# Hybrid encoder block on 8 cores: twelve units instead of ten opened in the head, cut unit by unit, and gate columns finished one at a time

## The chip, the cores and the metric

One Trainium2 chip, all 8 of its cores. Each core computes 1024 of the 8192 tokens (four cores for each of two sequences) and needs 32 tokens ahead of its own as a halo. No core talks to another. The metric is the device time of the slowest core, in microseconds (us).

## The reference, cut to what matters

```
ada = (silu(c) @ w_ada + b_ada).reshape(B, 3, 3, D)     # D = 2048: shift, scale, gate
h = x
n = modulate(rms_norm(h, g_ffn1), ada[:,0,0], ada[:,0,1])
h = h + 0.5 * ada[:,0,2] * swiglu(n, w1_in, w1_out)     # w1_in (2048, 2*5632)
n = modulate(rms_norm(h, g_mix), ada[:,1,0], ada[:,1,1])
... conformer and pooling branches, gates, w_out ...
h = h + 0.5 * ada[:,2,2] * swiglu(n, w2_in, w2_out)
return rms_norm(h, g_final)
```

Here swiglu(n) is (silu(n @ W_h) * (n @ W_u)) @ w_out. The change touches only what comes before and in the first swiglu.

## The kernel before, in words

Activations lie transposed, features on the 128 partitions and tokens along the rows. A core has T = 1056 tokens, in three blocks of 352 (TB3). hT holds the residual in float32, 16 chunks of 128 features; nT the normalised, modulated input in bf16, 16 chunks; U is a work area of 12544 words per partition that several buffers share: the products Bp (words 0 to 8448), two norm buffers Btn (8448 to 10560) and the sum of squares Bacc (10560 to 11616).

**The ring.** All weights are float32 in HBM and are cast to bf16 by transfers that GpSimd's queue issues (fill_slot, L314, the issue at L322) into a ring of NSLOT = 10 slots of 512 KB. Slots are used in turn, and a fill waits until the readers of the fill ten places ahead are done. Everything is issued in one program order per engine (S.add), and waits follow from the buffers read and written.

**The head** (ffn1_head, L898). Shift and scale of the first sub-layer come from w_ada, 32 tiles a0 to a31, each one slot and 16 matmuls of one column (ada_mm, L365). Two tiles give one chunk: VectorE finishes its columns (ada_cols, L373), multiplies a later chunk of hT by the rms factor (x_scale), and ScalarE writes the chunk of nT (x_mod). PE would idle meanwhile, so units are opened early. A unit u is 128 columns of W_h and of W_u, 96 matmuls for all 16 chunks and three blocks. It is cut into four parts over the chunks (KCUTS: 0 to 4, 4 to 7, 7 to 11, 11 to 16), so that a part can run as soon as its chunks exist. HEAD_ORDER writes down by hand the order of tiles (a5) and parts (u3.1 is part 1 of unit 3); it is the order of the fills and of PE's work. A part ends in PSUM; ScalarE copies part 0 to a float32 place of the unit (park, L884), VectorE adds parts 1 and 2 to it, and in the last part adds, has ScalarE take the silu, and multiplies into Bp (fin). Ten units park: 0 to 3 in the words of Bp, 4 to 9 in chunks 0 to 11 of hT, of which nT already exists. While the head runs, PSUM bank 7 is kept for the adaLN columns, so parts go through seven banks.

**After the head.** SyncE loads cbc, the conditioning vector spread over the partitions (1 MB), into Btn (L962), and reloads x into hT in four transfers (x_reload, L914), since hT has been scaled and parked over. Then ffn (L487) runs the 44 units in three thirds, 16, 16 and 12: in each, whole units (pair_mm, two slots each), then 16 w_out tiles (ffn_out_mm, 48 matmuls or fewer each), whose result is multiplied by the gate column ghT and added to hT. Between these, tick() (L352) takes the next item of a queue: first make_sbc, silu of cbc, then 112 items, each a 512 KB tile of w_adaD that VectorE multiplies by silu(c) and sums to one adaLN column (ada_item_dve, L380). Items 0 to 15 are the gate of the first sub-layer, and at item 15 all 16 gate columns are finished at once (ada_fin_b(0)). How many ticks a unit gets is set at L499:

```
if q > q_first:
    tick()
    tick()
    if q0 == 0 or q % 2 == 0 and q0 == 32 or q % 4 == 0 and q0 == 16:
        tick()
```

The first unit after the head gets one tick, behind its matmuls, and each w_out tile of the first two thirds one ahead of its fill. So in the first third there are 16 ticks in units 10 to 15, and item 15 comes at the first w_out tile; in the second third 36 ticks in the units.

Of the kernel before, what the change touches and what calls it, by code (L numbers as in the profile page):

```python
# [8 lines left out]
ALU = mybir.AluOpType  # L9
# [15 lines left out]
C_BADA = 16  # L25
# [21 lines left out]

NSLOT = 10
SLOT_E = 2048
UW = 12544  # L50

NHEAD = 10
KCUTS = ((0, 4), (4, 7), (7, 11), (11, 16))
HEAD_ORDER = (
# [6 lines left out]
).split()  # L61

class Sched:
# [89 lines left out]
def build_nc():  # L153
# [21 lines left out]
    with es:  # L175
# [7 lines left out]
        pp = sb("pp_sb", [P, NPP], F32)  # L183
        adaT = sb("adaT", [P, 144], F32)
        gsT = sb("gsT", [P, 48], F32)
        ghT = sb("ghT", [P, 48], F32)
# [33 lines left out]
        Bpp = Buf(None, "pp", 0, NPP, 4)  # L220
        Bada = Buf(None, "ada", 0, 144, 4)
        Bgs = Buf(None, "gs", 0, 48, 4)
        Bgh = Buf(None, "gh", 0, 48, 4)
# [171 lines left out]
        def ada_fin_b(s):  # L395
# [5 lines left out]
            op_ts(ghT[:, s * 16:(s + 1) * 16], adaT[:, s * 48 + 32:s * 48 + 48], fac, None, ALU.mult, None,  # L401
                  [Bada.r(0, s * 48 + 32, s * 48 + 48)], [Bgh.r(0, s * 16, (s + 1) * 16)])

        def sq_acc(d, a, b, first):
            acc = Bacc.ap3[:, 0, a:b]
            if first:
                op_act(acc, hT[:, d, a:b], AF.Square, [Bh.r(d, a, b)], [Bacc.r(0, a, b)])
                return
            op_act(nT[:, d, a:b], hT[:, d, a:b], AF.Square, [Bh.r(d, a, b)], [Bn.r(d, a, b)])
            op_tt(acc, acc, nT[:, d, a:b], ALU.add, [Bacc.r(0, a, b), Bn.r(d, a, b)], [Bacc.r(0, a, b)])  # L410
# [76 lines left out]
        def ffn(s, wi, wo, tbs, head, last):  # L487
            for (q0, q1) in ((0, 16), (16, 32), (32, NH)):
                q = q0
                if q0 == 0:  # L490
                    q = head()
                    q_first = q
                while q < q1:
                    sh = fill_kc(wi(q, 0))
                    su = fill_kc(wi(q, 1))
                    if q > q_first:
                        tick()
                        tick()
                        if q0 == 0 or q % 2 == 0 and q0 == 32 or q % 4 == 0 and q0 == 16:  # L499
                            tick()  # L500
                    ffn_evict(q - q0, pair_mm(sh, su, tbs, False), tbs)
                    if q == q_first:
                        tick()
                    q += 1
                kn = q1 - q0
                if q1 < NH:
                    for d in range(KC):
                        tick()
                        sl = fill_slot([(wo[d][:, q0:q1, :], kn, P, 0)])
                        ffn_out_mm(s, d, sl, kn, tbs)  # L510
                else:
                    last(lambda d: fill_slot([(wo[d][:, q0:q1, :], kn, P, 0)]), kn)
# [369 lines left out]
        rms_stats(TB3)  # L882

        def park(u, hu):  # L884
            if u < 4:
                return uview(2112 * u + T * hu, 1, T, F32)
            c = 2 * (u - 4) + hu
            return Buf(hT[:, c:c + 1, :], "h", c * T * 4, T, 4)

        def head_fill(item):  # L890
            if item[0] == "a":
                return fill_kc(w_ada[int(item[1:])])
            u, p = (int(v) for v in item[1:].split("."))
            k0, k1 = KCUTS[p]
            n = k1 - k0
            return fill_slot([(w1_head[u][:, 2 * P * k0:2 * P * k1], 1, 2 * P * n, 0)])

        def ffn1_head():  # L898
            late = []
            LASTP = len(KCUTS) - 1  # L900

            def run_late(keep):
                while len(late) > keep:
                    late.pop(0)()

            def x_scale(kc):
                op_tt(hT[:, kc, :], hT[:, kc, :], rs[:], ALU.mult, [Bh.r(kc), Brs.r(0)], [Bh.r(kc)])

            def x_mod(kc):
                op_act(nT[:, kc, :], hT[:, kc, :], AF.Identity,  # L910
                       [Bh.r(kc), Bgs.r(0, kc, kc + 1), Bada.r(0, kc, kc + 1)], [Bn.r(kc)],
                       bias=adaT[:, kc:kc + 1], scale=gsT[:, kc:kc + 1])

            def x_reload(c0, c1, key):  # L914
                S.add("sp", lambda e: e.dma_start(
                    out=hT[:, c0:c1, :], in_=xT[c0 * P:c1 * P, :].rearrange("(k p) t -> p k t", p=P)),
                    writes=[Bh.rr(c0, c1)], dma=("xr", key))

            for kc in range(4):
                x_scale(kc)  # L920
            for item in HEAD_ORDER:
                sl = head_fill(item)
                if item[0] == "a":
                    i = int(item[1:])
                    ada_mm(16 * (i % 2) + i // 2, sl)
                    if i % 2 == 1:
                        ada_cols(i // 2)
                        if i // 2 + 4 < KC:
                            x_scale(i // 2 + 4)
                        x_mod(i // 2)  # L930
                    continue
                u, p = (int(v) for v in item[1:].split("."))
                k0, k1 = KCUTS[p]
                n = k1 - k0
                pk = [park(u, hu) for hu in range(2)]
                for (x, y) in TB3:
                    w = y - x
                    ti = tctr[0] % 4
                    for hu in range(2):
                        sv = slot_view(sl, n, P, hu * n * P)  # L940
                        bk = new_bank()
                        for kc in range(k0, k1):
                            op_mm(psum[bk][:, 0:w], sv[:, kc - k0, :], nT[:, kc, x:y], kc == k0, kc == k1 - 1,
                                  reads=[slot_r(sl), Bn.r(kc, x, y)], writes=[psr(bk)])
                        pa, pr = pk[hu].ap3[:, 0, x:y], pk[hu].r(0, x, y)
                        if p == 0:
                            op_act(pa, psum[bk][:, 0:w], AF.Copy, [psr(bk)], [pr])
                        elif p < LASTP or hu == 1:
                            op_tt(pa, psum[bk][:, 0:w], pa, ALU.add, [psr(bk), pr], [pr])
                        else:  # L950
                            tctr[0] += 1
                            op_tt(tmp[:, ti, 0:w], psum[bk][:, 0:w], pa, ALU.add, [psr(bk), pr], [Btmp.r(ti, 0, w)])
                            op_act(tmp[:, ti, 0:w], tmp[:, ti, 0:w], AF.Silu, [Btmp.r(ti, 0, w)], [Btmp.r(ti, 0, w)])
                    if p == LASTP:
                        def fin(u=u, x=x, y=y, w=w, ti=ti, pa=pa, pr=pr):
                            op_tt(Bp.ap3[:, u, x:y], tmp[:, ti, 0:w], pa, ALU.mult, [Btmp.r(ti, 0, w), pr], [Bp.r(u, x, y)])
                        late.append(fin)
                        run_late(1)
            run_late(0)
            nbanks[0] = 8  # L960
            cb = Btn.ap3.rearrange("p a b -> p (a b)")[:, 0:D]
            S.add("sp", lambda e: e.dma_start(out=cb, in_=cbc), writes=[Btn.rr(0, 2)], dma="cb")  # L962
            for i in range(0, KC, 4):
                x_reload(i, i + 4, i)

            def make_sbc():
                op_act(sbc, cb, AF.Silu, [Btn.rr(0, 2)], [SBC_R])

            tickq.append(make_sbc)
            for t in range(112):  # L970
                def item(t=t):
                    ada_item_dve(t)
                    if t == 15:
                        ada_fin_b(0)
                    elif t == 63:
                        ada_fin_a(1)
                        ada_fin_b(1)
                    elif t == 111:
                        ada_fin_a(2)
                        ada_fin_b(2)  # L980
                tickq.append(item)
            return NHEAD

# [160 lines left out]
def _prep_inputs(inp):  # L1144
    x = np.asarray(inp["x"], dtype=np.float32)
    c = np.asarray(inp["c"], dtype=np.float32)
# [17 lines left out]
    w1t = tile_cols(inp["w1_in"])  # L1164
    w1h = np.empty((NHEAD, P, 2 * D), dtype=np.float32)
    for u in range(NHEAD):
        for (k0, k1) in KCUTS:
            n = (k1 - k0) * P
            w1h[u, :, 2 * P * k0:2 * P * k0 + n] = w1t[u][:, k0:k1].reshape(P, n)
            w1h[u, :, 2 * P * k0 + n:2 * P * k1] = w1t[NH + u][:, k0:k1].reshape(P, n)  # L1170
# [72 lines left out]
```

How the kernel before makes its waits and increments, by code:

```python
        def run_engine(ename, eng):  # L1102
            ops = S.ops[ename]
            for i, op in enumerate(ops):
                for (key, val) in op["waits"]:
                    if key[0] == "e":
                        eng.wait_ge(sem_e[key[1]], S.msnum[key[1]][val])
                    else:
                        eng.wait_ge(dma_sems[key[1]], val)
                ins = op["emit"](eng)
                if op["dma"] is not None:
                    ins.then_inc(dma_sems[op["dma"]], 16)
                elif op["ms"]:
                    ins.then_inc(sem_e[ename], 1)
# [18 lines left out]
            @block.sync  # L1133
            def _(e):
                run_engine("sp", e)
                e.wait_ge(sem_o, n_out)
```

## Time and profile before

| | us |
|---|---|
| median of 3 runs | 2600.87 |
| lowest and highest of them | 2597.87, 2666.51 |
| the profiled execution | 2596.2 |
| its span, slowest core (core 3) | 2594.6 |
| spans of the 8 cores | 2586.4 to 2594.6 |

The page divides the span into 40 slices of 65 us and gives each engine's busy share in tenths. PE is TensorE, PEld its weight loads, DVE VectorE, ACT ScalarE, POOL GpSimd and SP SyncE. A granted clock of 1.00 is 2.4 GHz, 0.50 is 1.2 GHz. L275 is the helper that issues all matmuls, L285 all activations, L289 and L300 VectorE's operations and L322 the fills, so rows are told apart by the tiles written and read: ps<-scb,ring are adaLN tiles, ps<-nT,ring parts and units, ps<-U,ring w_out tiles.

### The profile page before, as it was taken

What the parts mean: (1) busy time and instruction counts of PE and PEld (TensorE: products, weight loads), DVE (VectorE), ACT (ScalarE), POOL (GpSimd) and SP (SyncE); (2) the same over time, 40 slices, a digit from 0 to 9 for tenths busy, and PEclk for the clock granted to TensorE, in tenths of its full rate; (3) what the DMA queues carried; (4) which work ended last, traced back from release to release, by engine and by line L of the source; (5) the groups of instructions that cost most, each with busy time, mean ns of one, the idle gap of its engine ahead of it and who ended that gap; (6) DMA issues with size and microseconds to landing.
All of it is one profiled execution on the core that took longest, in us unless ns stands there. A gap on an engine that the chain in (4) does not pass through costs nothing.

```text
span 2594.6 us, 38158 instructions; the slowest of 8 cores (2586.4 to 2594.6 us)
## 1 busy us (share of the span) xinstructions
PE 2499.8 (96%) x14726; PEld 1405.4 (54%) x14726; DVE 1023.2 (39%) x1487; ACT 429.3 (17%) x772; POOL 336.9 (13%) x605
## 2 busy tenths in 40 slices
PE   1999999999999999999999999999999999999997
PEld 0566666666666666677544444444444444444445
DVE  5467555444454546646832224610021100211026
ACT  3422000100000012523511111510000000000013
POOL 1220111111111110000111100000000000000034
PEclk9999999999999999999999999999999999999999
DMA  9999999899998984843385452454444445444435
GB/s 232 159 165 197 193 171 154 148 159 159 162 154 139 166 153 99 183 89 70 68 188 94 77 108 47 82 98 80 71 80 79 73 74 82 75 73 81 68 63 167
DMA packets 103888, 310.05 MB, mean 119 GB/s; under 512 B 11808, under 2 KB 26528, under 8 KB 103584
## 3 DMA queue, kind: packets, MB, share of 16 engines
q0 software_dynamic: 79024, 260.12, 60.9%
q1 hardware_dynamic: 24688, 47.50, 5.6%
q8 instruction: 121, 1.98, 0.3%
q14 instruction: 55, 0.45, 0.1%
HBM read 546.09 MB, written 16.78 MB: 217 GB/s over the span
## 4 chain that ended last, share of the span: by engine, by line
PE 91%; DMA 5%; ACT 1%; DVE 1%; issue 1%; POOL 0%; DVEq 0%; SPq 0%; ACTq 0%; POOLq 0%
PE ps L275 91%; DMA ring<-w_head 2%; DMA ring<-w_ada 1%; ACT nT L285 1%; DMA hT<-xT 1%; DMA ring<-w_out 1%; DVE U L289 1%; DVE rs L306 0%; DVE hT L300 0%; ACT L285 0%; POOL ring L322 0%; ACT rs L285 0%; DVE rs L289 0%; SPq L337 0%; ACTq L1107 0%
## 5 line engine op out<-in xcount | busy, mean ns | idle before, releaser
L275 PE MATMUL ps<-nT,ring 128*128 128x352 bf16 (+3 forms) x9344 | 1650.3, 339 | 15.0 <-DMA ring<-w_head 8.2
L275 PEld LDWEIGHTS ps<-nT,ring 128*128 128x128 bf16 x9344 | 914.0, 98 | 737.9 <-issue 22.5
L275 PE MATMUL ps<-U,ring 128*128 128x352 bf16 (+3 forms) x4480 | 794.7, 339 | 3.1 <-DMA ring<-w_out 3.1
L275 PEld LDWEIGHTS ps<-U,ring 128*128 128x128 bf16 x4480 | 435.9, 98 | 355.9 <-issue 5.0
L285 ACT ACTIVATE tmp<-ps 128x512 f32<-128x512 f32 (+1 forms) x268 | 142.7, 535 | 1708.8 <-PE ps L275 1678.4
L289 DVE TENSOR_TENSOR U<-tmp,ps 128x352 bf16<-128x352 f32 (+1 forms) x190 | 113.1, 598 | 769.0 <-PE ps L275 759.1
L300 DVE SCALAR_TENSOR_TENSOR hT<-ps,ghT,hT 128x352 f32<-128x352 f32 (+3 forms) x288 | 182.8, 636 | 355.7 <-PE ps L275 355.7
L322 POOL DMA_DIRECT2D ring<-w_in x212 | 112.5, 532 | 1189.8 <-PE ps L275 1175.4
L385 DVE SCALAR_TENSOR_TENSOR ring<-ring,rs 128x2048 bf16<-128x2048 bf16 x112 | 253.0, 2286 | 13.6 <-DMA ring<-w_adaD 13.6
L322 POOL DMA_DIRECT2D ring<-w_out x118 | 62.8, 533 | 507.0 <-PE ps L275 498.0
L285 ACT ACTIVATE nT<-hT 128x512 bf16<-128x512 f32 (+4 forms) x138 | 79.1, 582 | 183.7 <-DVE hT L300 174.0
L300 DVE SCALAR_TENSOR_TENSOR tmp<-ps,pp_sb,tmp 128x512 f32<-128x512 f32 x54 | 40.5, 751 | 172.9 <-ACT tmp L285 156.2
L322 POOL DMA_DIRECT2D ring<-w_adaD x112 | 59.3, 533 | 259.9 <-PE ps L275 191.2
L289 DVE TENSOR_TENSOR U<-U,nT 128x352 f32<-128x352 f32 (+2 forms) x90 | 63.3, 703 | 73.0 <-ACT nT L285 70.8
L285 ACT ACTIVATE nT<-U,adaT,gsT 128x512 bf16<-128x512 f32 (+2 forms) x64 | 49.5, 814 | 24.6 <-DVE U L289 24.6
L289 DVE TENSOR_TENSOR hT<-ps,hT 128x352 f32<-128x352 f32 x90 | 44.3, 522 | 17.0 <-ACT hT L285 8.1
L275 PE MATMUL ps<-U,ones32D 128*128 128x352 f32 (+2 forms) x20 | 9.8, 608 | 42.7 <-DVE U L289 41.8
L289 DVE TENSOR_TENSOR U<-hT,rs 128x512 f32<-128x512 f32 (+2 forms) x64 | 43.6, 698 | 6.9 <-ACT nT L285 6.3
L289 DVE TENSOR_TENSOR U<-id,U 128x1152 bf16<-128x1152 bf16 x32 | 41.3, 1352 | 0.0
L289 DVE TENSOR_TENSOR hT<-hT,rs 128x1056 f32<-128x1056 f32 (+1 forms) x32 | 38.7, 1236 | 0.9
L306 DVE RECIPROCAL rs<-rs 128x352 f32<-128x352 f32 (+4 forms) x12 | 29.0, 2438 | 16.0 <-ACT rs L285 16.0
L285 ACT ACTIVATE nT<-hT,adaT,gsT 128x1056 bf16<-128x1056 f32 x16 | 20.3, 1267 | 85.4 <-DVE gsT L300 85.4
(67 smaller groups left out, 592.3 us busy)
## 6 DMA issues: line engine op xcount, KB each, us to landing
ring<-w_in POOLq DMA_DIRECT2D x212, 512.0 KB, 6.6
ring<-w_adaD POOLq DMA_DIRECT2D x112, 512.0 KB, 9.9
ring<-w_out POOLq DMA_DIRECT2D x80, 512.0 KB, 5.5
hT<-xT SPq DMA_DIRECT2D x8, 2112.0 KB, 23.6
ring<-w_ada POOLq DMA_DIRECT2D x32, 512.0 KB, 18.5
ring<-w_out POOLq DMA_DIRECT2D x38, 384.0 KB, 6.1
hscr<-hT SPq DMA_DIRECT2D x16, 512.0 KB, 12.9
hT<-hscr SPq DMA_DIRECT2D x16, 512.0 KB, 13.2
```

The lines of the kernel that those rows point to most:

```text
L275: e.matmul(o, l, r, start=st, stop=sp, skip_group_check=sk),
L285: return e.activation(o, i, f, **kw)
L289: S.add(eng, lambda e, o=out_ap, a=in0, b=in1, p=op: e.tensor_tensor(o, a, b, p), reads=reads, writes=writes)
L300: e.scalar_tensor_tensor(o, a, s, b, p0, p1), reads=reads, writes=writes)
L306: S.add("dve", lambda e, o=out_ap, i=in_ap: e.reciprocal(o, i), reads=reads, writes=writes)
L322: S.add("pool", lambda e, o=dst, i=src: e.dma_start(out=o, in_=i, max_dma_last_dim=8192), reads=first_rd, writes=[(("ring", s), eoff * 2, ...
L385: e.scalar_tensor_tensor(o, a, 1.0, b, ALU.mult, ALU.mult, accum_out=acc),
```

## The change

Twelve units are opened in the head instead of ten. Units 4 and 5 park in words 8448 to 12672 of U, that is in Btn, Bacc and the words behind it (UW grows by 128 words), units 6 to 11 in chunks 0 to 11 of hT. Units 0 to 2 are cut at chunks 3, 6 and 10, the others at 4, 7 and 11 as before. The order is written anew: u0.0 stands directly behind a5. The first whole unit is 12, so units 12 to 15 hold 10 ticks instead of 16; in the second third the units get 44 ticks instead of 36. Each of the 16 gate columns of the first sub-layer is finished at its own item.

```diff
--- before.py
+++ after.py
@@ -47,17 +47,20 @@
 
 NSLOT = 10
 SLOT_E = 2048
-UW = 12544
-
-NHEAD = 10
-KCUTS = ((0, 4), (4, 7), (7, 11), (11, 16))
+UW = 12672
+
+NHEAD = 12
+NPARK = 6
+CUTS_A = ((0, 3), (3, 6), (6, 10), (10, 16))
+CUTS_B = ((0, 4), (4, 7), (7, 11), (11, 16))
+KCUTS = [CUTS_A] * 3 + [CUTS_B] * 9
 HEAD_ORDER = (
-    "a0 a1 a2 a3 a4 a5 a6 a7 u0.0 u1.0 a8 u2.0 a9 u3.0 "
-    "a10 u4.0 a11 u5.0 u6.0 a12 a13 u0.1 u1.1 a14 u2.1 u3.1 a15 u7.0 "
-    "a16 u4.1 u5.1 a17 u6.1 u7.1 a18 a19 u8.0 u8.1 a20 a21 u0.2 u1.2 "
-    "a22 u2.2 a23 u9.0 a24 u9.1 u3.2 a25 u4.2 a26 u5.2 a27 u6.2 u7.2 "
-    "a28 u8.2 a29 u9.2 a30 a31 u0.3 u1.3 u2.3 u3.3 u4.3 u5.3 u6.3 u7.3 "
-    "u8.3 u9.3 "
+    "a0 a1 a2 a3 a4 a5 u0.0 a6 u2.0 u1.0 a7 u3.0 a8 u4.0 "
+    "u5.0 a9 a10 u6.0 a11 u8.0 u0.1 u2.1 a12 u1.1 a13 u7.0 u4.1 a14 "
+    "a15 u6.1 u3.1 u9.0 a16 u9.1 a17 u5.1 a18 u7.1 a19 u10.0 u8.1 u0.2 "
+    "a20 a21 u10.1 u1.2 u2.2 a22 a23 u8.2 a24 u4.2 a25 u3.2 u11.0 a26 "
+    "u11.1 u7.2 a27 a28 u5.2 u6.2 u10.2 a29 u9.2 a30 a31 u11.2 u0.3 u1.3 "
+    "u2.3 u3.3 u4.3 u5.3 u6.3 u7.3 u8.3 u9.3 u10.3 u11.3 "
 ).split()
 
 class Sched:
@@ -401,6 +404,12 @@
             op_ts(ghT[:, s * 16:(s + 1) * 16], adaT[:, s * 48 + 32:s * 48 + 48], fac, None, ALU.mult, None,
                   [Bada.r(0, s * 48 + 32, s * 48 + 48)], [Bgh.r(0, s * 16, (s + 1) * 16)])
 
+        def ada_gate0(d):
+            op_tt(adaT[:, 32 + d:33 + d], adaT[:, 32 + d:33 + d], pp[:, C_BADA + 32 + d:C_BADA + 33 + d], ALU.add,
+                  [Bada.r(0, 32 + d, 33 + d), Bpp.r(0, C_BADA + 32 + d, C_BADA + 33 + d)], [Bada.r(0, 32 + d, 33 + d)])
+            op_ts(ghT[:, d:d + 1], adaT[:, 32 + d:33 + d], 0.5, None, ALU.mult, None,
+                  [Bada.r(0, 32 + d, 33 + d)], [Bgh.r(0, d, d + 1)])
+
         def sq_acc(d, a, b, first):
             acc = Bacc.ap3[:, 0, a:b]
             if first:
@@ -496,7 +505,7 @@
                     if q > q_first:
                         tick()
                         tick()
-                        if q0 == 0 or q % 2 == 0 and q0 == 32 or q % 4 == 0 and q0 == 16:
+                        if q0 == 0 or q % 2 == 0 or q % 8 in (1, 7) and q0 == 16:
                             tick()
                     ffn_evict(q - q0, pair_mm(sh, su, tbs, False), tbs)
                     if q == q_first:
@@ -882,23 +891,21 @@
         rms_stats(TB3)
 
         def park(u, hu):
-            if u < 4:
+            if u < NPARK:
                 return uview(2112 * u + T * hu, 1, T, F32)
-            c = 2 * (u - 4) + hu
+            c = 2 * (u - NPARK) + hu
             return Buf(hT[:, c:c + 1, :], "h", c * T * 4, T, 4)
 
         def head_fill(item):
             if item[0] == "a":
                 return fill_kc(w_ada[int(item[1:])])
             u, p = (int(v) for v in item[1:].split("."))
-            k0, k1 = KCUTS[p]
+            k0, k1 = KCUTS[u][p]
             n = k1 - k0
             return fill_slot([(w1_head[u][:, 2 * P * k0:2 * P * k1], 1, 2 * P * n, 0)])
 
         def ffn1_head():
             late = []
-            LASTP = len(KCUTS) - 1
-
             def run_late(keep):
                 while len(late) > keep:
                     late.pop(0)()
@@ -930,8 +937,9 @@
                         x_mod(i // 2)
                     continue
                 u, p = (int(v) for v in item[1:].split("."))
-                k0, k1 = KCUTS[p]
+                k0, k1 = KCUTS[u][p]
                 n = k1 - k0
+                last = len(KCUTS[u]) - 1
                 pk = [park(u, hu) for hu in range(2)]
                 for (x, y) in TB3:
                     w = y - x
@@ -945,13 +953,13 @@
                         pa, pr = pk[hu].ap3[:, 0, x:y], pk[hu].r(0, x, y)
                         if p == 0:
                             op_act(pa, psum[bk][:, 0:w], AF.Copy, [psr(bk)], [pr])
-                        elif p < LASTP or hu == 1:
+                        elif p < last or hu == 1:
                             op_tt(pa, psum[bk][:, 0:w], pa, ALU.add, [psr(bk), pr], [pr])
                         else:
                             tctr[0] += 1
                             op_tt(tmp[:, ti, 0:w], psum[bk][:, 0:w], pa, ALU.add, [psr(bk), pr], [Btmp.r(ti, 0, w)])
                             op_act(tmp[:, ti, 0:w], tmp[:, ti, 0:w], AF.Silu, [Btmp.r(ti, 0, w)], [Btmp.r(ti, 0, w)])
-                    if p == LASTP:
+                    if p == last:
                         def fin(u=u, x=x, y=y, w=w, ti=ti, pa=pa, pr=pr):
                             op_tt(Bp.ap3[:, u, x:y], tmp[:, ti, 0:w], pa, ALU.mult, [Btmp.r(ti, 0, w), pr], [Bp.r(u, x, y)])
                         late.append(fin)
@@ -970,8 +978,8 @@
             for t in range(112):
                 def item(t=t):
                     ada_item_dve(t)
-                    if t == 15:
-                        ada_fin_b(0)
+                    if t < 16:
+                        ada_gate0(t)
                     elif t == 63:
                         ada_fin_a(1)
                         ada_fin_b(1)
@@ -1164,7 +1172,7 @@
     w1t = tile_cols(inp["w1_in"])
     w1h = np.empty((NHEAD, P, 2 * D), dtype=np.float32)
     for u in range(NHEAD):
-        for (k0, k1) in KCUTS:
+        for (k0, k1) in KCUTS[u]:
             n = (k1 - k0) * P
             w1h[u, :, 2 * P * k0:2 * P * k0 + n] = w1t[u][:, k0:k1].reshape(P, n)
             w1h[u, :, 2 * P * k0 + n:2 * P * k1] = w1t[NH + u][:, k0:k1].reshape(P, n)
```

## Rows read from the trace of the kernel before

**Rows 1.** The page: its head, the first of its parts, PE's slices.

```profile
span 2594.6 us, 38158 instructions; the slowest of 8 cores (2586.4 to 2594.6 us)
...
PE 2499.8 (96%) x14726; PEld 1405.4 (54%) x14726; DVE 1023.2 (39%) x1487; ACT 429.3 (17%) x772; POOL 336.9 (13%) x605
...
PE   1999999999999999999999999999999999999997
```

**Rows 2.** Waits of PE, core 3, 0 to 500 us: in total, times, longest.

```profile
PE ps L275 <- DVE U L289: 41.8, 1, 41.8
PE ps L275 <- DVE adaT L289: 11.9, 3, 10.7
PE ps L275 <- DMA ring<-w_head: 8.2, 5, 2.2
PE ps L275 <- DMA ring<-w_ada: 3.8, 3, 1.9
PE ps L275 <- DMA ring<-w_out: 3.1, 1, 3.1
PE ps L275 <- ACT nT L285: 2.3, 2, 1.8
```

**Rows 3.** Timeline of PE, core 3: start, us, form, count, idle before.

```profile
45.49 1.03 PE L275 MATMUL ps<-scb,ring 128*128 128x1 bf16 x32
...
58.82 0.99 PE L275 MATMUL ps<-scb,ring 128*128 128x1 bf16 x32 [0.62 <-DVE adaT L289]
...
64.41 8.89 PE L275 MATMUL ps<-nT,ring 128*128 128x352 bf16 x48 [2.16 <-DMA ring<-w_head]
...
190.54 46.56 PE L275 MATMUL ps<-nT,ring 128*128 128x352 bf16 x300 [1.60 <-DMA ring<-w_head]
237.25 86.08 PE L275 MATMUL ps<-nT,ring 128*128 128x352 bf16 x576 [0.15 <-DVE tmp L289]
326.47 18.84 PE L275 MATMUL ps<-U,ring 128*128 128x352 bf16 x114 [3.13 <-DMA ring<-w_out]
```

**Rows 4.** Windows, core 3: length, busy PE, PEld, DVE, ACT, POOL; clock, DMA share, GB/s.

```profile
20.00:40.00 20.00, 0.00 (x0) 0.00 (x0) 13.52 (x11) 11.87 (x12) 5.47 (x10) 1.00 1.02 289
27.00:190.00 163.00, 121.82 (x1178) 82.14 (x1178) 99.33 (x195) 55.53 (x88) 38.17 (x72) 0.98 1.05 171
320.00:340.00 20.00, 16.87 (x103) 10.44 (x101) 10.70 (x15) 0.46 (x1) 4.23 (x8) 0.91 1.03 172
330.00:440.00 110.00, 110.00 (x737) 72.12 (x736) 58.66 (x76) 0.00 (x0) 15.83 (x30) 1.00 1.04 170
440.00:460.00 20.00, 20.00 (x136) 13.11 (x134) 11.46 (x14) 1.73 (x4) 3.17 (x6) 1.00 0.51 89
```

**Rows 5.** Cores, and timeline of PE on core 6.

```profile
core 6: 2586.4 us, clock 0.992
...
318.49 26.71 PE L275 MATMUL ps<-U,ring 128*128 128x352 bf16 x178
```

**Rows 6.** DMA, 27 to 190 us: queues with packets, MB, share; one issue row.

```profile
q0 software_dynamic: 9415, 25.12, 99.5%
q1 hardware_dynamic: 509, 2.52, 4.7%
...
ring<-w_head POOLq DMA_DIRECT2D x20, 256.0 KB, 18.6
```

**Rows 7.** SyncE's queue: cbc; landing of the x reloads (tile hT, 200 to 330 us).

```profile
8.34 7.28 SPq L962 DMA_DIRECT2D U<-cbc  x1
...
DMA to landing us min/median/max: 20.5/25.6/40.4
```

**Rows 8.** DMA, 330 to 430 us: the queue of the fills.

```profile
q0 software_dynamic: 4649, 16.92, 103.2%
```

**Rows 9.** Timeline of VectorE in the last parts, two blocks' first operations.

```profile
196.31 0.52 DVE L289 TENSOR_TENSOR tmp<-ps,U 128x352 f32<-128x352 f32 x1
...
197.80 0.52 DVE L289 TENSOR_TENSOR tmp<-ps,U 128x352 f32<-128x352 f32 x1
```

## The prediction

> **What bounds the kernel now.** I read the head of the page first: TensorE (PE) is busy for 96% of the span of 2594.6 us, and the slice in which it isn't is the first [rows 1]. Only 4%, some 95 us, is to be had without taking work away, so I asked next where PE waits. The waits of PE up to 500 us [rows 2] are nearly all there is before 1000 us: 41.8 us for the statistics of x, 11.9 us for VectorE's adaLN columns, 8.2 + 3.8 + 3.1 us for weights in flight and 2.3 us for normalised chunks.
>
> The timeline of PE shows what kind of stretch each is in [rows 3]. From 45.5 us to 190.5 us PE gets its work in small pieces (an adaLN tile of 16 one-column matmuls, then one part of a unit), with gaps. At 190.54 us the first last part (u0.3) starts; from there come 300 matmuls of last parts, 576 matmuls of whole units (96 each), and one wait of 3.13 us in front of the first w_out tile, which starts at 326.47 us. Between 27 and 190 us the 16 DMA engines are busy all the time (share 1.05) while PE is busy for 122 of 163 us [rows 4]: the head is paced by transfers. From 326 us on the picture turns: PE never idles from 330 to 460 us, and the DMA share falls to 0.51 in 440 to 460 us, which I read as a full ring [rows 4].
>
> Another core says the same more strongly. Core 6 starts its first w_out tile at 318.49 us and ends at 2586.4, core 3 at 326.47 and 2594.6 [rows 1, 3, 5]: 2267.9 and 2268.1 us from there to the end. So the time is the start of that tile plus 2268 us, unless the change makes new waits behind it. The question is when that tile can start.
>
> **The change part by part.**
>
> *Bytes ahead of u0.3.* Call H the start of u0.3. Before, the queue carries 32 adaLN tiles of 512 KB and ten units' first three parts, 4, 3 and 4 chunks: 256 KB for four [rows 6], so 256 + 192 + 256 KB each, then 320 KB of u0.3: 16.78 + 7.21 + 0.33 = 24.32 MB. After: three units with 192 + 192 + 256 = 640 KB, nine with 704 KB, 384 KB of u0.3: 16.78 + 8.45 + 0.39 = 25.63 MB. That is 1.31 MB more. Against it, the 1 MB of cbc, which SyncE issues at 8.3 us and which therefore travels in front of the head [rows 7], now waits for the park of u4 in that buffer. Behind it on SyncE stand only the four reloads of x, and they wait for later parks anyhow. A float32 transfer isn't halved on the way: with x in flight 289 GB/s are written, with casts alone 170 [rows 4]; so I count its bytes half, 0.52 MB. Net +0.79 MB. From 27 to 190 us the queues carried 25.12 MB with cast and 2.52 MB without [rows 6], 26.38 MB so counted, or 161.8 GB/s; 0.79 MB takes 4.9 us. H moves from 190.5 to 195.4.
>
> *Can PE do the added work by then?* Parts 0 to 2 are 660 matmuls before and 774 after, 114 more, at 86.08 us / 576 = 149.4 ns [rows 3]: 17.0 us more work in 4.9 us more time. From the first part to H there were 126.1 us; the work in them was 98.6 us and 24 adaLN tiles of about 0.42 us (two in 0.99 us with the last one's drain [rows 3]; 10.1), so 17.4 us of gaps and of half clock (1.2 GHz). After: u0.0 needs chunks 0 to 2 only, that is a5; a4 and a5 run at 58.82 and their columns and the chunk's activation take till about 61.9, against a start at 64.41 now that waits for the transfer (which also comes two adaLN tiles sooner). From 61.9: 774 x 0.1494 = 115.6 and 26 x 0.42 = 10.9, so 188.4; 7.0 us are left until 195.4 for gaps and clock. Of the waits for a normalised chunk (2.3 us, two [rows 2]) one sits where u0.1 stands directly behind the adaLN tile it needs; the new order puts another part between at most such places. I take the 7 us as just enough. If not one microsecond of idle were recovered, H would be at 190.5 + 17.0 = 207.5; if the transfers ran at the 169.2 GB/s of the later stretch [rows 8], H would stay at about 190, where PE becomes the limit. I take 195.4, since the DMA share of 1.05 is the row nearest to it.
>
> *VectorE and ScalarE.* Each middle part costs six additions of 0.52 us; two more units have four middle parts, 12.5 us on top of 99.3 busy us in 163 [rows 4]: 112 of 168. In the last parts it is nearly full: it takes three operations per block, 1.49 us from block to block, as does PE with ten matmuls [rows 9]: they are matched, and the wait of 0.15 us is all it costs. Three units with six chunks in the last part give PE 1.79 us a block and VectorE slack. The six added groups of three operations lie beside PE's matmuls. ScalarE has 55 busy us in 163 and isn't near. If VectorE lost its match by 0.1 us a block, 36 blocks would cost 3.6 us.
>
> *From H to the first w_out tile.* 3 x 36 + 9 x 30 = 378 last-part matmuls and 4 units of 96: 762 x 0.1494 = 113.8, and 0.15. Core 3 took 46.56 us for its first 300 [rows 3], where 44.8 are due; I keep these 1.7 us. 195.4 + 113.8 + 0.15 + 1.7 = 311.1.
>
> *Is the weight there?* Before, the queue had 32 + 20 + 12 + 16 slots to carry ahead of that tile; after it has 32 + 24 + 8 + 10: the two units less and six gate tiles put off. Six slots of 0.524 MB less, at 169.2 GB/s 18.6 us, and cbc's 3.1 us come back, so the tile that landed at 326.5 could land at 311.0. It is no later than PE, but no earlier. Ring releases of the twelve last parts come one per 4.5 to 5.4 us against 3.1 us for a full slot, so some DMA time is wasted there; the x reloads wait for parks on units 6 to 11, about 234 to 252 us, and with the 40 us that the slowest took [rows 7] are in by 292, 19 us ahead of their first reader. I therefore allow 0 to 3 us of wait and take none, so the drop of the clock behind the wait goes too: 320 to 340 us has clock 0.91 and 103 matmuls where 136 fit [rows 4], 4.9 us, of which 3.1 are the wait and 1.7 the clock. Gain: 326.47 - 311.1 = 15.4, and 1.7.
>
> *Gate columns.* Column d is finished by two operations of one column each, right behind its dot product. At the d-th tile item d + 9 has run, so none is late. Of 32 such operations each takes more than nothing and less than the 0.52 us of a 352-column addition [rows 9]: at most 17 us, rather a third of that for one column, beside VectorE's idle half (58.7 busy of 110 us [rows 4]). I cost it at nothing; were that cover gone, 5 us.
>
> *Six gate tiles moved to the second third.* Its units go from 68 to 76 slots in 16 units, 4.75 each. At PE's 14.34 us a unit they need 4.75 x 3.10 = 14.7 us of transfers (0.524 MB at 169.2 GB/s [rows 8] is 3.10 us): 0.38 us short per unit, 6.1 us in all. It starts with a full ring (DMA 0.51 at 440 to 460 [rows 4], and each of the 16 w_out tiles ahead of it takes PE 7.17 us for two slots of 3.10, which gives 15 us). With about five slots a unit the ten slots hold one pair ahead, 14.3 less its own two loads, 8.1 us of lead. 6.1 is under 8.1: I charge 1 us for uneven units. In the last third the tick rate is as before; the last ticks are empty.
>
> The profile shows no stretch where more than 170 GB/s of cast weights are written, 340 GB/s read, and 4.75 slots need 348. The Trainium skill, "DMA: Bandwidth & Descriptors", Specifications, puts the limit of HBM at about 358 GB/s for each core; by it the second third would have no shortage at all. The trace lies below that, and the measurement decides.
>
> **Sum.** -15.4 - 1.7 + 1 = -16.1 on the profiled execution of 2596.2 us: 2580.1. The median of the runs is 4.7 us above that execution, so 2584.8, said as **2585 us**, 0.6% below 2600.87.
>
> **Rivals.**
> - *PE doesn't recover the head's idle time.* Gaps bound to adaLN columns and to the first transfers stay (11.9 us of waits for VectorE are untouched), and added parts only lengthen the head: H at 207, w_out at 323. Then only the wait and its clock go: 2600.9 - 4.8 = 2596. For it: a head with both PE and DMA at over 90% couples through ten slots. Against: 17 us of gaps are there, and the added parts are in front of them. 0.14.
> - *Transfers still bound the first w_out tile.* cbc and the reloads now fall together with the units' loads; a wait of 3 to 5 us and 1.7 of clock come back: 2590. 0.14.
> - *The other side: the second third runs dry.* It decides at a rate under about 162 GB/s. At the 156.7 GB/s at which 25.58 counted MB had landed by 190.5 us a slot takes 3.35 us, a unit 15.9, short by 1.57: 25.1 us, less 8.1 of lead, and some five waits with 1.7 us of clock each, 25.5 together: 2585 + 25.5 = 2610, slower than now. For it: that rate is this kernel's, with eight cores reading. Against: 330 to 440 us has 169.2 [rows 8]. 0.06.
> - *More than forecast.* The head at 169 GB/s, H at 190.5: 2580, and with no half clock 2578. 0.12.
>
> **How the numbers follow.** Forecast 0.54, with 2581 to 2589 its own. Range 2575 to 2600: it holds all but the other side and part of the last. A measurement of this kernel tells about 2% from no change, 52 us; the whole first idle stretch is less. Faster by over 2%: 0.01; within: 0.97; slower: 0.02.
>
> **What would show it.** u0.3 of the slowest core at 193 to 198 us; its first w_out tile at 309 to 314, with no wait for w_out; from there to the end 2268 us; DMA share near 1.0 in the second third and no PE wait in it. Wrong: u0.3 beyond 203; a wait for ring<-w_in or ring<-w_out between 430 and 660 us; a wait for cbc's activation or for hT reloads at the first w_out evictions.

## The result and the profile after

The changed kernel takes 2592.53 us (median of 16 runs), beside 2597.61 us for 16 runs of the kernel before on the same chip: a ratio of 0.9981, 95% interval 0.9972 to 0.9989, so about 5 us faster. The forecast was 16 us. (In some runs the cores of one die were at a lower clock; ratios leave these out, and where a median below is far from its ratio, this is why.)

The head of the page of the changed kernel, and the slices of PE and of the transfers, to be put beside [rows 1]:

```profile
span 2590.2 us, 38329 instructions; the slowest of 8 cores (2579.1 to 2590.2 us)
...
PE 2498.0 (96%) x14726; PEld 1403.9 (54%) x14726; DVE 1044.5 (40%) x1553; ACT 436.0 (17%) x784; POOL 340.1 (13%) x609
...
PE   1999999999999999999999999999999999999997
...
DMA  9998998999998974843385552454444444444445
GB/s 222 146 161 160 225 172 146 172 170 171 170 171 144 167 137 92 193 83 63 77 182 86 86 106 41 82 98 81 71 83 75 74 74 82 77 71 80 68 63 167
```

PE's busy time is the same within 2 us (2499.8 before), as it must be: only idle time can go. The second slice, 65 to 130 us, carries 146 GB/s; in the kernel before it carries 159:

```profile
GB/s 232 159 165 197 193 171 154 148 159 159 162 154 139 166 153 99 183 89 70 68 188 94 77 108 47 82 98 80 71 80 79 73 74 82 75 73 81 68 63 167
```

The waits of PE on its slowest core, 4, 0 to 500 us, to be put beside [rows 2]:

```profile
PE ps L278 <- DVE U L292: 42.8, 1, 42.8
PE ps L278 <- DVE adaT L292: 11.9, 3, 10.9
PE ps L278 <- DMA ring<-w_head: 6.7, 6, 2.2
PE ps L278 <- ACT nT L288: 3.1, 3, 1.6
PE ps L278 <- DMA ring<-w_ada: 1.5, 1, 1.5
PE ps L278 <- DVE hT L292: 0.8, 1, 0.8
PE ps L278 <- DVE gsT L303: 0.6, 1, 0.6
```

The wait for w_out is gone, as forecast. The waits for transfers in the head are 8.2 us on this core, after 12.0 on core 3 of the kernel before; waits for ScalarE and VectorE are about 1.4 us more. One core against another misleads here: summed over the timelines of all eight cores, PE's idle time between its first part and H went up, from 9.2 to 11.8 us (means). Now the timeline of PE on the same core, for [rows 3]:

```profile
60.74 0.45 PE L278 MATMUL ps<-nT,ring 128*128 128x352 bf16 x1
61.56 0.45 PE L278 MATMUL ps<-nT,ring 128*128 128x352 bf16 x1 [0.37 <-ACT nT L288]
63.08 4.85 PE L278 MATMUL ps<-nT,ring 128*128 128x352 bf16 x16 [1.06 <-ACT nT L288]
...
76.30 3.29 PE L278 MATMUL ps<-nT,ring 128*128 128x352 bf16 x21 [1.63 <-ACT nT L288]
...
129.72 0.54 PE L278 MATMUL ps<-scb,ring 128*128 128x1 bf16 x16 [1.46 <-DMA ring<-w_ada]
131.74 2.85 PE L278 MATMUL ps<-nT,ring 128*128 128x352 bf16 x18 [1.48 <-DMA ring<-w_head]
...
137.31 11.36 PE L278 MATMUL ps<-nT,ring 128*128 128x352 bf16 x66 [2.24 <-DMA ring<-w_head]
...
201.29 61.80 PE L278 MATMUL ps<-nT,ring 128*128 128x352 bf16 x402 [1.70 <-DMA ring<-w_head]
263.87 57.44 PE L278 MATMUL ps<-nT,ring 128*128 128x352 bf16 x384 [0.78 <-DVE hT L292]
321.15 114.72 PE L278 MATMUL ps<-U,ring 128*128 128x352 bf16 x768
```

The run of 402 matmuls behind the last adaLN tile is u11.2 (24) and the twelve last parts (378); so the first last part, H, starts 24 x 0.149 = 3.6 us behind its start, at about 204.9 us. The forecast said 193 to 198. The first w_out tile starts at 321.15, not at 309 to 314. The rest is as forecast: 2590.2 - 321.15 = 2269.05 us.

One core misleads, since they spread over 11 us. The table takes the same three points from the timelines of all eight cores and gives their means (us). The first pair is the chip of the forecast. The kernel before and the changed one were profiled once more on a second chip, since the experiments ran on other chips, where the kernel before takes 2604 to 2606 us; the second pair is that.

| | first part | H | first w_out tile | from there to the end |
|---|---|---|---|---|
| before | 63.2 | 189.0 | 323.2 | 2267.3 |
| changed | 58.9 | 203.5 | 318.8 | 2267.7 |
| before, second chip | 65.1 | 193.2 | 330.5 | 2268.3 |
| changed, second chip | 60.3 | 206.9 | 322.7 | 2270.2 |

H moved by 14.5 and 13.7 us, where 4.9 were forecast. That is nearly the whole miss: on the chip of the forecast the first w_out tile came 4.4 us sooner and not 15.4, 11.0 us missed, and 9.6 of them are H.

### The profile page after: what moved, and what is told of

It is laid out like the page before. It is cut to its first block, busy times and chain, and to the rows that moved or that the text cites. A ratio compares the mean times of both kernels' runs of the same rounds, so it can differ in the third digit from the quotient of the medians.

```text
span 2590.2 us, 38329 instructions; the slowest of 8 cores (2579.1 to 2590.2 us)
## 1 busy us (share of the span) xinstructions
PE 2498.0 (96%) x14726; PEld 1403.9 (54%) x14726; DVE 1044.5 (40%) x1553; ACT 436.0 (17%) x784; POOL 340.1 (13%) x609
## 4 chain that ended last, share of the span: by engine, by line
PE 90%; DMA 4%; DVE 3%; ACT 1%; issue 1%; SPq 0%; DVEq 0%; POOL 0%; ACTq 0%; POOLq 0%
PE ps L278 90%; DMA ring<-w_head 2%; DMA hT<-xT 1%; ACT nT L288 1%; DVE U L292 1%; DVE hT L292 1%; DVE rs L309 1%; DMA U<-hT 0%; SPq L611 0%; DVE hT L303 0%; ACT L288 0%; ACT rs L288 0%; DVE rs L292 0%; SPq L340 0%; DVEq L1115 0%
## 5 line engine op out<-in xcount | busy, mean ns | idle before, releaser
L278 PE MATMUL ps<-nT,ring 128*128 128x352 bf16 (+3 forms) x9344 | 1650.0, 339 | 14.5 <-DMA ring<-w_head 6.7
L292 DVE TENSOR_TENSOR U<-ps,U 128x352 f32<-128x352 f32 x90 | 44.1, 521 | 13.9 <-PE ps L278 9.1
L288 ACT ACTIVATE U<-ps 128x352 f32<-128x352 f32 (+2 forms) x74 | 31.7, 440 | 34.6 <-PE ps L278 32.4
```

Source lines behind the costliest of these rows:

```text
L278: e.matmul(o, l, r, start=st, stop=sp, skip_group_check=sk),
L288: return e.activation(o, i, f, **kw)
L292: S.add(eng, lambda e, o=out_ap, a=in0, b=in1, p=op: e.tensor_tensor(o, a, b, p), reads=reads, writes=writes)
```

## The experiments

Beside each run stands H and the first w_out tile, again as means over its eight cores. H depends a little on the cuts: with all twelve units cut at 4, 7 and 11, 18 matmuls (2.7 us) more lie ahead of it than in the changed kernel, and 18 fewer behind it. The experiments ran on three chips, on which the kernel before takes 2604 to 2606 us.

**The marks on the second chip.** Both kernels unchanged.

> The kernel before itself, for its profile on the same chip: time within 0.2% of its other runs, first last part 187 to 192 us, first w_out tile 320 to 327.

> The changed kernel itself, beside the kernel before on the same chip, as the mark for the runs of this call. All theories: 4 to 6 us faster than before, first last part some 14 us later than before's.

Measured: the kernel before 2603.86 us in its profiled run, H 193.2 and w_out 330.5, a little later than expected. The changed kernel 2599.58, ratio 0.9970 (0.9958 to 0.9983), H 206.9: 13.7 us later.

**Do transfers pace the head?** One edit in both kernels: half of each w_ada tile is fetched.

```diff
-                return fill_kc(w_ada[int(item[1:])])
+                return fill_slot([(w_ada[int(item[1:])][:, 0:8, :], 8, P, 0)])
...
-                op_mm(psum[ADA_BANK][:, col:col + 1], sv[:, kk, :], ...
+                op_mm(psum[ADA_BANK][:, col:col + 1], sv[:, kk % 8, :], ...
```

> The kernel before with w_ada's tiles fetched by half (8 of 16 chunks, used twice, so shift and scale are computed from half of the rows): 32 fills of 256 KB in place of 512, some 35 us less of transfer time, the same matmuls. If transfers pace the head: the first last part at about 176 to 180 us in place of 193, the first w_out tile at 306 to 310. If the adaLN chain or TensorE paces it: first last part within 3 us of 193.

> The changed kernel with the same half tiles of w_ada. TensorE's own work is all that is left: the first last part at 60 + 116 + 11 and some 6 us of gaps, 191 to 196 in place of 207, the first w_out tile at 306 to 311, no sooner than in before_light: where transfers don't pace the head, opening two more units there gains nothing. If transfers did not pace it, the first last part stays at 204 or later.

Measured: H 178.5 and w_out 315.8 before; H 192.3 and w_out 308.0 changed. H fell by 14.7 and 14.6 us (this pair ran on a third chip): transfers pace the head in both kernels. With them out of the way two more units cost 13.8 us of H, near the 17.0 of TensorE's work that they are. But the last sentence of the expectation fell. The changed kernel still reaches the w_out tile 7.8 us sooner, as on the second chip with full tiles, and the kernel before reaches it at 315.8, not at 306 to 310. On core 5 of before_light, the slowest, the timeline of PE shows why:

```profile
299.60 2.55 PE L275 MATMUL ps<-nT,ring 128*128 128x352 bf16 x16 [0.15 <-issue]
303.30 12.09 PE L275 MATMUL ps<-nT,ring 128*128 128x352 bf16 x80 [1.15 <-DMA ring<-w_in]
318.45 26.75 PE L275 MATMUL ps<-U,ring 128*128 128x352 bf16 x169 [3.07 <-DMA ring<-w_out]
```

The whole units behind the head, with five slots each, are short of transfers by themselves. So the 7.8 us have two parts. 17.0 us of matmuls moved ahead of H and cost 13.8 there: 3.2 us. Behind H the matmuls are 130.9 us before and 113.9 after, and what comes on top of them falls from 6.3 to 1.8 us, since fewer units and ticks stand ahead of the tile: 4.5 us. With full tiles on the second chip the parts are 3.3 and 4.4, on the chip of the forecast 2.5 and 1.8.

**Is it the length of the rows?** The cuts make more rows of 1536 bytes. I took the kernel before and issued each head fill as two of half the row.

```diff
-            return fill_slot([(w1_head[u][:, 2 * P * k0:2 * P * k1], 1, 2 * P * n, 0)])
+            return fill_slot([(w1_head[u][:, 2 * P * k0 + h * P * n:2 * P * k0 + (h + 1) * P * n],
+                               1, P * n, h * P * n) for h in range(2)])
```

> The kernel before with each fill of a head part issued as two of half the row (1024 and 768 bytes a partition), same bytes. Theory R: a packet has a fixed cost of about 0.12 us, so each part needs some 0.9 us more of the transfer engines, 27 us over 30 parts: the first last part at 208 to 217 (189.0 before), the time 20 to 27 us more. Rival C (bytes alone count, or transfers don't bind): 189 to 191, the time as before.

Measured: H 193.7, w_out 330.7, against 193.2 and 330.5 of the kernel before on the second chip (this run was on another); 2609.89 us in one run, against 2604.3. Theory R said 208 to 217, and with its fixed cost per packet it falls. (Whether a queue of nothing but long rows is faster isn't tested by this; the next run bears on it.) The queue of the fills on core 3, 45 to 190 us, first with the halved rows, then in the kernel before:

```profile
q0 software_dynamic: 13222, 22.79, 106.0%
```

```profile
q0 software_dynamic: 8748, 22.97, 104.1%
```

Half again as many packets, and 0.8% fewer bytes.

**Full slots.** Parts 0 to 2 of two neighbouring units in one fill. The host layout puts the parts of a pair side by side, and the order names pairs (p0.0 is part 0 of units 0 and 1); all units are cut at 4, 7 and 11, and the parts are spread evenly.

```diff
+            if item[0] == "p":
+                k0, k1 = KCUTS[2 * u][p]
+                n = k1 - k0
+                return fill_slot([(w1_head[u][:, 4 * P * k0:4 * P * k1], 1, 4 * P * n, 0)])
```

> Same twelve units, same bytes; parts 0 to 2 of two neighbouring units come in one fill (18 fills of 4096 or 3072 bytes a partition in place of 36 of 2048 or 1536). Theory R (the head is bound by transfers, and short rows cost more per byte: 0.25 us for a packet of 2048 bytes against 0.39 for 4096): some 14 us of transfer time go, the first last part (mean over cores 203.5 us in the changed kernel) moves to 192 to 196, the first w_out tile (318.8) to 304 to 309, the time to about 2580. Rival C (the gaps hang on the chain of adaLN columns, and TensorE has no more room): the first last part stays at 202 to 206, the time at 2592.

Measured: 2591.32 us, ratio 0.9945 (0.9927 to 0.9963), some 14 us faster than before: the lowest ratio here, though its interval overlaps that of the even order below. H is 200.6 (the run of matmuls starts at 193.5, and the last pair takes 7.2 of it), w_out 314.6, where 304 to 309 were expected. The waits of PE on its core 3, 0 to 340 us:

```profile
PE ps L278 <- ACT nT L288: 3.9, 3, 1.8
PE ps L278 <- DMA ring<-w_out: 3.0, 1, 3.0
PE ps L278 <- DVE gsT L303: 1.8, 3, 0.6
PE ps L278 <- DVE hT L292: 0.9, 1, 0.9
PE ps L278 <- DMA ring<-w_head: 0.6, 1, 0.6
```

Between the first part and H not one core waited for a transfer. H missed the 192 to 196: the head is now TensorE's own, 62.2 + 118.3 of parts + 10.1 of adaLN tiles + 6.6 of short waits = 197.2, and the rest, 3.4, I take for half clock. It mixes three edits (full slots, old cuts, even order), so the next runs take them apart.

**Which part of the change is it?** Ten units with the new order and cuts (the items of units 10 and 11 taken out, the old ticks), and twelve units with the old cuts (the first three parts behind a7).

```diff
-NHEAD = 12
+NHEAD = 10
-KCUTS = [CUTS_A] * 3 + [CUTS_B] * 9
+KCUTS = [CUTS_A] * 3 + [CUTS_B] * 7
```

> The new order, the new cuts and the late cbc, but ten units and the old ticks. First part 4 us sooner than before (59 against 63). Theory R: transfer time ahead of the first last part falls by cbc's 3 us and little else, so it starts at 185 to 187 (189.0 before); the first w_out tile stays bound by its own fill, 320 to 323, and the time within 3 us of before. Rival C: the first last part also 4 us sooner, 185; the time 4 us less than before.

> Twelve units, all cut at 4, 7 and 11, the first three parts behind a7. Theory R: the start of the first part (4 us later, 63) doesn't matter, the transfers set the first last part: 203 to 206, time within 2 us of the changed kernel. Rival C: everything moves by the later start, 207 to 208, time 4 us more than the changed kernel, no faster than before.

Measured: ten units in the new order take 2612.14 us, ratio 1.0035 (1.0018 to 1.0053), H 198.2 and w_out 339.6. The theories had said 185 to 187. So the new order, the new cuts and the late cbc without the two units make the kernel slower. From the first part to H, 32.0 us are idle or half clock, after 19.9 in the run with halved rows, which has the old order, on the same chip. Twelve units with the old cuts: ratio 0.9979 (0.9964 to 0.9993), H 209.6, w_out 322.2; neither range for H held, but less the 2.7 us of the cuts it is the 206.9 of the changed kernel. So a first part at 62 and one at 60 lead to the same w_out tile (322.2 and 322.7, on two chips): the early u0.0 bought nothing. Beside the ten units of the same chip (339.6 and 1.0035) it also tells what two more units are worth in a bunched order: 17 us at the w_out tile and 0.56% of the time.

**Is it the late cbc?** In the kernel before, its load is made to wait for the fifth row of products.

```diff
-            S.add("sp", ... out=cb, in_=cbc), writes=[Btn.rr(0, 2)], dma="cb")
+            S.add("sp", ... out=cb, in_=cbc), reads=[Bp.r(4)], writes=[Btn.rr(0, 2)], dma="cb")
```

> The kernel before with the load of cbc held back until the fifth row of products is written, nothing else. If the transfers' time is additive, as the prediction counted it: first last part 3 us sooner (186), first w_out tile as before or up to 2 us later, time within 2 us. If the late cbc is what cost ten_new_order its 9 us (it then falls together with the reloads of x ahead of the w_out tile): 5 to 9 us slower than before.

Measured: H 190.6 (2.6 us sooner), w_out 329.7, 2605.43 us beside 2603.86. The first account holds (it is one run), and cbc is not what costs.

**The order.** The same items, the same cuts, but three parts to two adaLN tiles throughout; once with the old cuts and once with the new. The start of the order with the new cuts:

```diff
-    "a0 a1 a2 a3 a4 a5 u0.0 a6 u2.0 u1.0 a7 u3.0 a8 u4.0 "
-    "u5.0 a9 a10 u6.0 a11 u8.0 u0.1 u2.1 a12 u1.1 a13 u7.0 u4.1 a14 "
...
+    "a0 a1 a2 a3 a4 a5 u0.0 a6 u1.0 a7 u2.0 a8 u3.0 a9 "
+    "u4.0 u5.0 a10 u6.0 a11 u7.0 u0.1 a12 u8.0 u1.1 a13 u2.1 a14 u3.1 "
...
```

> Twelve units, cut at 4, 7 and 11, single fills, but the parts spread evenly, three to two adaLN tiles. Theory O (an order that bunches short fills lets the ten slots fill up with work for TensorE, so that few full-size fills are under way, 128 GB/s from 90 to 100 us, and TensorE starves later): the dips go, DMA waits of TensorE fall under 5 us, the first last part at 197 to 201, the first w_out tile 312 to 316, time 4 to 7 us less than the changed kernel. Rival R (only the length of the rows counts): as twelve_old_cuts, the first last part 203 to 207, time within 2 us of the changed kernel.

> twelve_even once more, for its ratio, beside even_new_cuts. Theory O: ratio 0.994 to 0.997, the first w_out tile again 314 to 318. Rival K: as even_new_cuts minus 3 us, since all its units have the old cuts.

> The changed kernel's cuts and its early u0.0, and the parts spread evenly, three to two adaLN tiles. Theory O (the order costs, not the cuts): 5 to 8 us less than the changed kernel's 2599.6, ratio to before 0.993 to 0.996, first w_out tile 313 to 317 (322.7). Rival K (the cuts cost): no better than the changed kernel, 321 to 325, ratio 0.997.

Measured: with the new cuts 2592.1 us, ratio 0.9952 (0.9934 to 0.9970), H 200.9, w_out 316.4. With the old ones H 203.2 and 203.4 (197 to 201 expected), w_out 315.8 and 315.9; 2593.3 and 2594.9 us on the chip where the changed kernel took 2599.6, and 2591.3 and 2591.4 on the third; the runs gave no ratio. Cuts make no difference at the w_out tile, the order makes 6 to 7 us (6.9 between twelve_even and the changed kernel on one chip, 6.3 between two chips with even_new_cuts). Rival K and rival R both fall. The windows of core 3 (columns as in [rows 4]), first the changed order, then the even one with the same cuts:

```profile
90.00:100.00 10.00, 10.00 (x82) 6.71 (x81) 5.03 (x12) 5.47 (x12) 2.09 (x4) 1.00 1.03 130
120.00:130.00 10.00, 8.97 (x86) 5.93 (x85) 6.28 (x15) 3.88 (x7) 2.26 (x5) 1.00 1.05 137
130.00:140.00 10.00, 5.78 (x53) 3.52 (x54) 5.07 (x12) 1.27 (x1) 2.11 (x4) 0.80 1.06 146
45.00:190.00 145.00, 120.53 (x1135) 80.15 (x1134) 85.33 (x177) 51.41 (x90) 31.73 (x60) 0.92 1.04 151
```

```profile
90.00:100.00 10.00, 10.00 (x83) 6.69 (x81) 3.65 (x9) 5.17 (x13) 2.11 (x4) 1.00 1.07 169
120.00:130.00 10.00, 10.00 (x96) 6.86 (x94) 8.51 (x21) 2.19 (x3) 2.63 (x5) 1.00 1.04 161
130.00:140.00 10.00, 7.80 (x80) 5.22 (x78) 8.06 (x19) 1.27 (x1) 2.40 (x5) 1.00 0.99 134
45.00:190.00 145.00, 126.45 (x1199) 84.75 (x1198) 92.18 (x192) 49.44 (x89) 32.77 (x62) 0.98 1.05 160
```

The share of the transfer engines says "busy" in all eight rows; only the last column tells them apart. The even order isn't free of dips either: its own comes at 130 to 140 us. In the changed order TensorE is at work for all of 90 to 100 us while the weights come at 130 GB/s, and then it runs short: 120.5 us busy in 145, against 126.5.

**Where in the order?** The even order up to a15 and the changed one behind it, and the reverse.

> The changed kernel with the same parts up to a15, but these spread evenly; the rest of the order as changed. Theory O: the dip of the transfers at 90 to 100 us (127 GB/s) rises to 150 or more, and 2 to 4 of the 6 us between the changed order and the even one come back: first last part at 203 to 205 (206.9 changed, 200.9 even). If the later stretch alone costs: 206 to 208.

> The complement: the changed order up to a15, the even one from there. Theory O: the dip at 90 to 100 us stays, the one at 120 to 130 us (135 GB/s) goes, first last part at 202 to 205. If the early stretch alone costs: 206 to 208.

Measured, means over eight cores:

| order | GB/s 90 to 100 us | 120 to 130 us | 130 to 140 us | MB, 45 to 190 us | H | w_out |
|---|---|---|---|---|---|---|
| changed | 127 | 135 | 159 | 22.06 | 206.9 | 322.7 |
| even up to a15 | 153 | 133 | 167 | 22.36 | 205.8 | 321.1 |
| even behind a15 | 125 | 165 | 139 | 22.43 | 203.6 | 319.9 |
| even throughout | 165 | 160 | 134 | 22.84 | 200.9 | 316.4 |

The early dip goes with its own stretch of the order, as expected. The late one doesn't go: with the even order behind a15 it stands 10 us later. Over the whole head the even order writes more all the same, as the bytes show. 1.1 us of H come from the early stretch (2 to 4 expected), 3.3 from the late one, 6.0 from both. These are single runs, of 2596.26 and 2600.05 us. The second is no faster than the changed kernel's 2599.6 although its w_out tile comes 2.8 us sooner: seven of its cores wait 0.4 to 3.9 us ahead of the first w_out tile of the second third, and from the first w_out tile to the end it takes 2271.2 us.

**The moved ticks.** The old rule for the third tick in the second third, and eight items left out so that nothing is over.

```diff
-                        if q0 == 0 or q % 2 == 0 or q % 8 in (1, 7) and q0 == 16:
+                        if q0 == 0 or q % 2 == 0 and q0 == 32 or q % 4 == 0 and q0 == 16:
...
-            for t in range(112):
+            for t in [i for i in range(112) if i < 56 or i >= 64]:
```

> The changed kernel with the old rule for the third tick, and eight items of w_adaD left out (eight gate columns of the mixer are set to 0), so that the second third carries 68 slots and not 76 and nothing is left over at its end. If the moved ticks cost what the wait ahead of the first w_out tile of the second third shows (1.5 to 2.4 us on five of eight cores, and the half clock behind it): no such wait, and the time from the first w_out tile to the end 2267 to 2268.5 in place of 2270.2, mean over cores. The first w_out tile stays at 320 to 325. If they cost nothing: 2269.5 or more.

Measured: from the w_out tile to the end 2267.3 us, 2270.2 in the changed kernel on the second chip, and no wait of PE between 330 and 960 us on any core. The timeline of core 1, first the changed kernel, then this one:

```profile
559.74 108.61 PE L278 MATMUL ps<-nT,ring 128*128 128x352 bf16 x727
670.16 90.11 PE L278 MATMUL ps<-U,ring 128*128 128x352 bf16 x603 [1.81 <-DMA ring<-w_out]
```

```profile
559.81 103.39 PE L278 MATMUL ps<-nT,ring 128*128 128x352 bf16 x692
663.03 97.27 PE L278 MATMUL ps<-U,ring 128*128 128x352 bf16 x651
```

The two kernels ran on different chips. On the chip of this run the other kernels with twelve units take 2267.8 to 2271.2 us for the same stretch, so the eight moved ticks cost some 0.5 to 4 us, differently in each. The wait at this place is in the trace of every other kernel with twelve units, on one to seven cores, and in none with ten. On the chip of the forecast only one core waited there, for 1.0 us.

## Why the prediction was wrong, point by point

- *The bound.* Right: the time is the start of the first w_out tile plus 2267 to 2271 us, in every kernel run here (means over the cores).
- *Bytes ahead of u0.3.* The bytes and cbc's share were right (cbc alone: 2.6 us of H, 3 reckoned). The step that failed is the rate, "161.8 GB/s; 0.79 MB takes 4.9 us". It was measured on the old order and carried over as if it were the transfers' own. The changed order wrote 22.06 MB from 45 to 190 us, mean over cores, where the old one wrote 23.03 on the same chip, 4% less, with the same share of 1.04. H moved by 13.7 to 14.5 us, not by 4.9. Of the 9 us missing, the order is 6: the even one has H at 200.9, 7.7 behind the kernel before (on another chip, and with 22.84 MB in the same window).
- *"I take the 7 us as just enough."* They weren't. From the first part to H there were 17.1 us of idle and half clock before (189.0 - 63.2 - 108.7) and 18.1 after (203.5 - 58.9 - 126.5). Nothing was recovered. Only with half of w_ada's bytes are 6.6 us left (192.3 - 59.2 - 126.5), the 7 that the forecast had with all of them. The start came 4.3 us sooner; on core 4, 3.1 us went again in waits for normalised chunks and 2.4 us in half clock in the first part (16 matmuls in 4.85 us, 2.4 at full rate). The trace has no granted clock for core 4 there; core 1, with 4.47 us for the same 16, has 0.50 from 60 to 65 us.
- *From H to the w_out tile.* 115.3 us against 115.7 reckoned: right. The wait for w_out went, with its half clock. VectorE cost 0.78 us rather than 0.15.
- *Second third.* 1 us charged; 0.4 us measured on the forecast's chip, 2 on the second, where the wait appears at the place that the sum of slots points to. The lead of 8.1 us that the ring was credited with was too much.
- *The rivals.* The first one, "PE doesn't recover the head's idle time", is what happened: it said H 207 and w_out 323 (the latest core, 1, has 207.9 and 322.49, the slowest, 4, has 204.9 and 321.15), and a gain of 4.8 us, 5.1 measured. It had a chance of 0.14. I had written for it that ten slots couple a transfer queue and an engine that are both over 90% busy (PE's share of the head was 75%, 121.8 of 163 us [rows 4]), and set it aside because "the added parts are in front of" the gaps. They were in front, but behind a slower queue. The rival's numbers came true, not its reason: it bound the gaps to the adaLN columns, and the kernels with half of w_ada's bytes show that most of them hang on transfers.
- *The range* of 2575 to 2600 us holds the median of 2592.5, but that owes something to its width: the size of the gain was missed by a factor of three. The 2600.87 that it started from, a median of three runs, is 2597.61 with sixteen.

Why the order slows the transfers is open. Shown is that neither halving the rows nor the late cbc does it, that the order of the same items sets how much is written, and that fills that use the whole slot leave no wait for transfers and no window under 161 GB/s. My expectation had been that a bunch of short fills leaves too few bytes under way. The traces speak against it. Counting what was issued and hadn't landed (means over the cores), the changed order has 1981 KB in 5.6 fills under way at 90 to 100 us, where it writes 127 GB/s, but 2010 KB in 5.4 fills at 70 to 80 us, where it writes 158; and at 120 to 130 us it has 2788 KB and writes 135 GB/s, while the even order writes 160 with 2496 KB. What does change in the slow windows is the time of a packet: at 90 to 100 us one of 2048 bytes takes 358 ns, after 254 over the whole stretch from 45 to 190 us. What makes the packets slow there no run shows; rows of different lengths in one queue are a candidate that was not tested alone. No run changed the number of slots.

## What to carry to other kernels

A rate taken from a saturated queue belongs to the order that fed it: when the order changes, bound the sum by the rate of its worst windows too, and read GB/s, since the busy share stays at 1. Where a ring of fixed slots feeds an engine that is nearly as busy as the queue, try the same items in an even order, or in whole slots, before judging the change: two more units gave 0.9970 of the kernel before in the bunched order, 0.9952 in an even one and 0.9945 with full slots, the last two not to be told apart. What must not be concluded is that the order was worth more than the units: ten units in the bunched order gave 1.0035. Ask of an earlier start where the time would come out again: here the engine waited it off within 20 us.

## What was not expected of the hardware

Halving a fill's rows (2048 to 1024 and 1536 to 768 bytes a partition) cost almost no throughput: 22.90 MB against 23.03 from 45 to 190 us, mean over cores, though half again as many packets were moved. In the kernels with whole w_ada tiles the transfers' busy share stayed between 1.02 and 1.10 from 40 to 190 us while what they wrote ranged from 125 to 175 GB/s in windows of 10 us, means over the cores. With the same items in another order the same stretch carried 22.06 or 22.84 MB.
